# Sixteen value pages in one burst behind the sixth granule, in a hybrid decoder step

### What does this kernel compute?

```python
# decoder_layer, cut
u = rms_norm(x, norm_mix_pre[l]) @ w_in[l]
hq, hf, hi, hgate, dq, dk, dv, g_hg, g_da = jnp.split(u, IN_SPLIT_POINTS, axis=-1)
o_hg, s_new = hgrn2_recurrence(hq, hf, hi, lb, s0)              # per head
k_all = jnp.concatenate([past_k, k], axis=1)                    # samples: cached keys
v_all = jnp.concatenate([past_v, v], axis=1)                    # samples: cached values
o_da = diff_attend(q, k_all, v_all, q_pos, k_pos, rel_bias_table, lam)

# diff_attend, cut
p = jax.nn.softmax(s, axis=-1).reshape(b, 2, DA_HEADS, lq, lk)
pd = p[:, 0] - lam * p[:, 1]
return jnp.einsum('bhqk,bkhv->bqhv', pd, v)
```

### What does the change do?

The value pages of a round are loaded and used in one run of sixteen, behind D5, in place of two runs of eight behind D3 and D6. In the ring D4 and D5 move ahead of the value pages, D6 behind them; what each load waits for changes with it. The work on ScalarE and VectorE keeps its places. The last round keeps its order.

```diff
-ROUND = (items("A", 0, 2) + BURSTS[0] + items("A", 2, 6) + BURSTS[1] + items("A", 6, 8) + items("D", 0, 4)
-         + items("V", 0, 8) + items("D", 4, 7) + items("V", 8, 16) + items("D", 7, 8))
+ROUND = (items("A", 0, 2) + BURSTS[0] + items("A", 2, 6) + BURSTS[1] + items("A", 6, 8) + items("D", 0, 6)
+         + items("V", 0, 16) + items("D", 6, 8))
...
             next_head(2)
             turn(pe, r)
             next_head(3)
-            values(pe, r, 0)
             next_head(4)
             next_head(5)
-            next_head(6)
+            values(pe, r, 0)
             values(pe, r, 1)
             new_values(pe, r)
+            next_head(6)
             next_head(7)
             turn_back(pe, r)
```

### What did one profiled run look like?

How to read it: one execution, slowest core, us unless ns; L and a number is a source line. 1 busy time by engine, 2 the same in 40 slices (tenths; PEclk the granted TensorE clock), 3 DMA queues, 4 the chain that set the end, 5 groups by cost and what they waited for, 6 DMA issues and landing times.

```text
span 1876.7 us, 39620 instructions
## 1 busy us (share of the span) xinstructions
PE 1860.2 (99%) x15318; PEld 1768.6 (94%) x15318; DVE 1066.6 (57%) x1440; ACT 809.1 (43%) x1075; POOL 132.4 (7%) x172
## 2 busy tenths in 40 slices
PE   9999999999999999899999999999999999999998
PEld 9999888888888888799999999999999999999998
DVE  8444667566665676675548654544545445545455
ACT  6333535445434354453446433333333334445454
POOL 1023111011110110100000000000000000000000
PEclk9999999999999999999999999999999999999999
DMA  8876989999999999877554454445544445444541
GB/s 316 183 259 221 374 345 353 386 353 373 353 362 372 367 374 353 337 279 248 174 165 138 158 168 159 162 144 171 168 160 161 151 165 164 162 159 159 164 156 57
DMA packets 125183, 444.38 MB, mean 237 GB/s; under 512 B 15749, under 2 KB 19861, under 8 KB 125056
## 3 DMA queue, kind: packets, MB, share of 16 engines
q1 hardware_dynamic: 112720, 402.31, 59.7%
q0 software_dynamic: 11168, 39.72, 7.2%
q10 hardware_dynamic: 1232, 1.47, 0.2%
HBM read 423.50 MB, written 22.54 MB: 238 GB/s over the span
## 4 chain that ended last, share of the span: by engine, by line
PE 95%; DMA 2%; DVE 2%; issue 1%; ACT 0%; SPq 0%; DVEq 0%; ACTq 0%
PE ps L448 50%; PE ps L437 6%; PE ps L438 6%; PE ps L439 6%; PE ps L1878 5%; PE ps L1879 5%; PE ps L1880 5%; PE ps L1009 3%; PE ps L980 3%; PE ps L1520 3%; DMA raw<-ck 1%; DMA gates<-uT 0%; DMA raw<-w_hg 0%; PE ps L991 0%; DVE ffn L1840 0%
## 5 line engine op out<-in xcount | busy, mean ns | idle before, releaser
L373 DVE TENSOR_TENSOR w_lo<-raw,w_hi 128x1024 fp32r<-128x1024 f32 x416 | 507.9, 1236 | 456.5 <-ACT w_hi L368 244.9
L368 ACT ACTIVATE w_hi<-raw 128x1024 fp32r<-128x1024 f32 x236 | 245.7, 1054 | 369.0 <-PE ps L448 302.4
L1878 PE MATMUL ps<-hid_hi,w_hi 128*128 128x320 f32 x680 | 203.4, 299 | 0.0
L1879 PE MATMUL ps<-hid_hi,w_lo 128*128 128x320 f32 x680 | 203.3, 299 | 0.0
L1880 PE MATMUL ps<-hid_lo,w_hi 128*128 128x320 f32 x680 | 203.3, 299 | 0.0
L396 ACT ACTIVATE w_hi<-raw 128x1024 fp32r<-128x1024 f32 x124 | 127.7, 1051 | 153.6 <-DMA raw<-w_in 143.4
L448 PE MATMUL ps<-x_hi,w_hi 128*128 128x320 f32 x1200 | 191.0, 303 | 1.0 <-ACT w_hi L380 1.0
L448 PEld LDWEIGHTS ps<-x_hi,w_hi 128*128 128x128 f32 x1200 | 169.3, 189 | 11.8 <-issue 7.3
L448 PE MATMUL ps<-x_hi,w_lo 128*128 128x320 f32 x1136 | 177.5, 299 | 0.0
L448 PE MATMUL ps<-x_lo,w_hi 128*128 128x320 f32 x1072 | 167.5, 299 | 0.0
L448 PEld LDWEIGHTS ps<-x_hi,w_lo 128*128 128x128 f32 x1136 | 161.9, 189 | 0.0
(11 more groups left out here) (365 smaller groups left out, 3093.6 us busy)
## 6 DMA issues: line engine op xcount, KB each, us to landing
raw<-w_in SPq DMA_DIRECT2D x176, 512.0 KB, 8.1
raw<-w_up SPq DMA_DIRECT2D x176, 512.0 KB, 3.5
raw<-ck SPq DMA_DIRECT2D x128, 512.0 KB, 6.6
raw<-cv SPq DMA_DIRECT2D x128, 512.0 KB, 7.0
raw<-w_dn SPq DMA_DIRECT2D x88, 512.0 KB, 3.5
raw<-w_out SPq DMA_DIRECT2D x32, 512.0 KB, 4.3
uT<-stage POOLq DMA_DIRECT2D x14, 640.0 KB, 7.7
raw<-w_hg SPq DMA_DIRECT2D x16, 512.0 KB, 5.1
```

The costliest lines, as they stand in the source:

```text
L368: act.activation(w_hi[slot % HALVES][:, :], raw[slot][:, :], ACT.Copy).then_inc(hi_ready, 1)
L373: dve.tensor_tensor(w_lo[half][:, :], raw[slot][:, :], w_hi[half][:, :].bitcast(F32), ALU.subtract).then_inc(lo_ready, 1)
L1878: pe.matmul(ps[:, m, 0:T], wh[:, c], xh, **dict(add, start=q == 0))
L1879: pe.matmul(ps[:, m, 0:T], wl[:, c], xh, **add)
```

### What were the times without the change?

| What | Before |
|---|---|
| median of three runs | 1877.3 us (1876.77 to 1877.57) |
| profiled execution, its own time | 1878.23 us |
| its span | 1876.7 us |
| TensorE busy | 1860.2 us (99%) |
| VectorE / ScalarE / GpSimd busy | 1066.6 / 809.1 / 132.4 us |
| granted TensorE clock | 1.00 |
| share of the chain that ended last: PE / DMA / DVE | 95% / 2% / 2% |
| low half of a granule (`w_lo`, VectorE), mean | 1.24 us |
| high half of a granule (`w_hi` of `w_in`, ScalarE), mean | 1.05 us |
| value pages: loads, size, median from issue to landing | 128, 512 KB, 7.0 us |

### What was expected?

TensorE was taken to bound the rounds, so last-coming waits cost their full length. Waits of 5 us less 0.3 us for a switch, over seven rounds about 31 us, gave 1908 us, range 1889 to 1922 us.

### Faster or slower?

Slower: a run takes 2.6% more time than it did.

The changed kernel takes 1927.89 us (median of four runs, 1923.89 to 1929.08) against 1877.03 us before: 1.0259 times as long, 95% interval 1.0246 to 1.0272. The profiled execution spans 1927.5 us where the one before spanned 1876.7 us, so it shows the 50.8 us that are to be explained.

What follows compares the result with a forecast made beforehand.

Steps and rivals of the forecast that it cites:

- saved switch: On TensorE, one switch between products and pages fewer per round, saving about 0.3 us a round (an estimate).
- The sum: Over seven rounds on TensorE: 5 us of waits less 0.3 us, about 31 us slower.
- The waits as such: TensorE waits each round 2 us ahead of granule 6 and about 3 us ahead of granule 7.
- two microseconds of latency: In the load queue, some 2 us (estimate) added to granule 6's moving time of 6.7 us before it lands.
- The late granule 6: Fifth in line, it lands near 8.7 us; products go on at 9.8 us, the burst ends near 7.5 us.
- The norm in front of granule 7: Roots (2.13 us) and reciprocal (2.14 us) precede granule 7's low half: over 6 us against 3.3 us of products.

### Why was the prediction right in its mechanism and wrong in its size?

The prediction said slower, and gave the reason that the runs bear out: the last value pages and granules 6 and 7 of the next head's weights (blocks of 512 KB, as the pages) take the slots of the first pages, so their loads are issued only inside the run of pages and TensorE waits for them. It put that at 5 us a round, less 0.3 us for a saved switch, and 31 us in all: 1908 us, 1922 us at most; measured are 1927.89 us. The sum has a slip: seven times 4.7 us is 32.9 us, which would have made 1910 us.

The main cause of the 50.8 us between the two profiled executions is that TensorE waits for loads released too late, and that its clock falls behind these waits. Its idle time grew by 31.9 us: the new waits are 12.7 us for pages, 7.9 us ahead of granule 6, and 13.0 us ahead of granule 7, whose low half stands behind granule 6's late split, the roots and the norm. The same 15318 matmuls took 18.9 us longer. When the awaited loads were taken out of the run (the products of four pages read slots already filled, and granules 6 and 7 were loaded ahead of the pages), the same sixteen pages in one run ended at 1887.0 us with the clock at 0.999.

Point by point:

- **The step that failed: the sum counted the waits alone.** "5 us less 0.3 us, over seven rounds about 31 us" took every product at the speed of before. The idle time grew by 31.9 us, near the sum, and that is in part luck: at full clock seven rounds of 5.36 us would make 37.5 us. The products' busy time, which the sum left as it was, grew by 18.9 us. In a round whose clock stayed at 1.00 the products took 0.7 us longer, and the round took 82.3 us in place of 76.2 us, 6.1 us more where the forecast had 4.7. In six of the seven rounds the granted clock fell to 0.50, which is 1.2 GHz, behind the waits, and these rounds took 1.4 to 2.0 us more than the one at full clock. Taken at some 1.5 us each, the six falls cost about 9 us; without them the kernel would have come to about 1919 us (an estimate), near the upper end of the range, and with them it lies outside. The clock's mean of 0.992 over 1927.5 us stands for about 15 us of busy time, more than these 9 us, as a part of the slower products fills time in which TensorE would else wait for granule 7. The Trainium skill, "TensorE: Matmul & The Clock Gate", section "HAM oscillation — how this bites in real kernels", tells of a loop whose waits for DMA let the clock fall each time round; this trace agrees in six of its seven rounds, in one of them with a clock of 0.50 from 431 to 437 us behind a standstill from 427.8 to 430.3 us.
- **Standing still lowers the clock, though not each time; the run of pages does not.** Without awaited loads the run kept 1.00 in all seven rounds. With idle products put into the waits the clock also stayed at 1.00 through the run and both granules, although that kernel was slower as a whole (1965.2 us) for a new gap elsewhere.
- **The waits as such were sized about right, but shared out wrongly.** Forecast were 2 us ahead of granule 6 and 3 us ahead of granule 7 in each round, and none at the pages. In a round at full clock they were 1.38, 2.79 and 1.19 us, 5.36 us in all. Pages 14 and 15 came just too late, which the forecast had not priced, although its own terms say it of page 15: 0.4 us, four transfers of 1.26 us and two microseconds of latency make 7.4 us from the start of the run, and the run without a wait comes to that page after 6.7 us.
- **The late granule 6.** Its load was issued 2.6 us after the pages began and its split started after 9.4 us; forecast was a landing at 8.7 us. The two microseconds of latency in it were about right: where loads hardly queue (the FFN, some 160 GB/s) 512 KB take 3.5 us from issue to landing, 2.2 us more than the 1.26 us for the bytes at 416 GB/s.
- **The norm in front of granule 7 was right, and worth more than its wait.** With the roots and the norm one place earlier the kernel took 1904.0 us: 12.9 us less idle time, and 11.7 us less busy time, as the clock then fell in three rounds only. At full clock a round took 78.95 us in place of 82.32 us, 3.4 us less, for a wait of 2.79 us.
- **The saved switch was real and small.** Each time TensorE turns to pages there is a gap of 0.17 us ahead of the first page's weights; seven of sixteen such gaps went, 1.2 us, where the forecast had 2 us for the whole switch. No run measures the switch by itself.
- **Neither half is free.** The new order of loads with the old order on TensorE took 1902.3 us, as granule 6 still lands later than the two granules ahead of it can hide; TensorE's new order with the old order of loads took 1921.4 us, with 25.5 us of waits for pages. Moving granules 6 and 7 ahead of all pages, at TensorE's new order, gave 1905.4 us: their waits went, and those at the pages grew to 20.2 us.

### What carries over to other kernels?

In a ring of slots, ask of each load which use releases its slot, and how much other work TensorE has between that use and the load's own: here a load needed some 9 us from the start of the run, and the run with its tail lasts about 7.5. A burst longer than the ring allows turned prefetch into a wait on every pass, although the queue had bandwidth left elsewhere. When a wait on TensorE is priced, price the whole round and not the wait alone: here 5.4 us of waits made a round 6.1 us longer at full clock, and 7.5 to 8.2 us longer where the clock fell behind them.

### What did the runs show of the hardware that was not expected?

- The clock fell although no single wait was long: in the round at 430 us the standstill was 2.54 us, with one of 0.66 us behind it. In the round at 590 us, with 5.36 us of waits in four pieces, it stayed at 1.00. Which of the two happens differs from round to round of the same loop. With granules 6 and 7 loaded ahead of all pages it fell in a round whose longest wait was 1.14 us, the first of four (1.14, 0.65, 0.68, 0.66 us) with a page's products between them.
- 38 more matmuls in the loop of a round on TensorE (15584 against 15318 over seven rounds) brought a gap of some 3.9 us at each of the six returns to the loop's start, 23.5 us in all, and the instruction queue's packets rose from 44 to 98. That the loop's code was loaded anew on each return is argued from these rows and was not tested by itself. The Trainium skill, "Runtime: NRT & Kernel Launch", section "Instruction fetch mechanics", says that a taken branch to code that is not at hand makes the engine fetch it by DMA before it goes on; this trace agrees, with 54 more packets, nine for each of the six gaps.
